# Attention tokens ordered by residue modulo four, and the value copies shared between ScalarE and VectorE

### What does this kernel compute?

```python
# dilated attention of one layer, per group (window, dilation) in ((128,1), (512,4), (2048,16))
def dilated_mixer(x, k_sh, v_sh, cos, sin, norm_g, w_q, q_norm_g, w_o):
    Bn, Sn, _ = x.shape
    h = rms_norm(x, norm_g)
    q = (h @ w_q).reshape(Bn, Sn, N_GROUPS, HEADS_PER_GROUP, ATT_HEAD)
    q = apply_rope(rms_norm(q, q_norm_g[:, None, :]), cos, sin)
    outs, lses = [], []
    for gi, (window, dilation) in enumerate(DILATED_GROUPS):
        o, l = dilated_window_attention(q[:, :, gi], k_sh[:, :, gi], v_sh[:, :, gi], window, dilation)
        outs.append(o)
        lses.append(l)
    alpha = jax.nn.softmax(jnp.stack(lses), axis=0)
    o = jnp.einsum('gbsh,gbshd->bshd', alpha, jnp.stack(outs))
    return o.reshape(Bn, Sn, O_WIDTH).astype(x.dtype) @ w_o
```

### What does the change do?

The 256 tokens of the attention are ordered by residue modulo four: tile r holds residue 2r in partitions 0 to 63 and residue 2r + 1 in partitions 64 to 127. Masks, rotary tables, row roots and all copies between token order and tile order follow. For groups 1 and 2 only the two 64 x 64 blocks of the same residue are scored, both written to the same 64 columns in the two partition halves, so a query tile and head has 384 columns of scores instead of 512. Mask, exponent, normalising, turning (3 blocks instead of 4) and the copy of the turned weights work on 384 columns. So that turned weights and values meet in the same partitions, the values of group 1 must stand in partitions 0 to 63 and those of group 2 in 64 to 127, for each residue: the blocks that keep their partition half are copied by ScalarE in two instructions, and two blocks of 64 x 128 that change halves by VectorE (`move_v`), which waits for ScalarE's copy. `move_v(0)` stands in VectorE's program between `norm_rotate(1, 0)` and `norm_rotate(1, 1)` (in the first pass ahead of `half_lo(p + 1, 0)`), `move_v(1)` behind `norm_rotate(1, 1)`. TensorE's first projection of the next pair into bank r also waits for `move_v(r)`.

```diff
@@ -54,18 +54,21 @@
     out["levels"] = np.concatenate([m[:, 0:HD] + m[:, HD:P] for m in lev[:LEVELS - 1]], 1)
     out["eye2"] = np.concatenate([(p % HD == f[:, 0:HD])], 1).astype(np.float32)
     for r in range(RT):
-        t = 2 * p + r
+        t = 4 * (p % HD) + 2 * r + p // HD
         parts = []
         for g, (window, dil) in enumerate(GROUPS):
-            s = np.concatenate([2 * f + c for c in (range(RT) if g == 0 else [r])], 1)
+            if g == 0:
+                s = np.concatenate([4 * (f % HD) + 2 * c + f // HD for c in range(RT)], 1)
+            else:
+                s = 4 * f[:, 0:HD] + 2 * r + p // HD
             ok = (t >= s) & ((t - s) % dil == 0) & (t - s <= window)
             parts.append(np.where(ok, 0.0, NEG).astype(np.float32))
         out[f"mask{r}"] = np.concatenate(parts, 1)
     inv = (10000.0 ** (-np.arange(0, HD, 2, dtype=np.float32) / HD)).astype(np.float32)
     ang = np.arange(T, dtype=np.float32)[:, None] * inv[None, :]
     cos, sin = np.cos(ang).astype(np.float32), np.sin(ang).astype(np.float32)
-    c = np.concatenate([cos, cos], 1).reshape(P, RT, HD).transpose(1, 0, 2)
-    s = np.concatenate([-sin, sin], 1).reshape(P, RT, HD).transpose(1, 0, 2)
+    c = np.concatenate([cos, cos], 1).reshape(HD, RT, 2, HD).transpose(1, 2, 0, 3).reshape(RT, P, HD)
+    s = np.concatenate([-sin, sin], 1).reshape(HD, RT, 2, HD).transpose(1, 2, 0, 3).reshape(RT, P, HD)
     out["cos"] = np.concatenate([c[r] for r in range(RT)], 1)
     out["sin"] = np.concatenate([s[r] for r in range(RT)], 1)
     return out
@@ -294,20 +297,24 @@
         UNITS, RAWS = 6, 3
         EARLY_PIECES = {2: 0, 3: 1, 4: 2, 5: 3}
         wpj = ctx.enter_context(nc.sbuf_tensor("wpj", [P, 2, 2, HALF], F32R))
-        pr, pT = (pr0, pr1), (pT0, pT1)
+        NS = T + P
+        pr, pT = ([v[:, :, 0:NS] for v in pair] for pair in ((pr0, pr1), (pT0, pT1)))
         OUT_BANKS = (0, 1, 3, 2)
         KEY_BANKS, QUERY_BANKS = (6, 2, 7, 3), (4, 5, 6, 7)
         SUMS, JOIN_TURNS = ((0, 0), (0, 1), (1, 0), (1, 1)), ((0, 0), (1, 0), (0, 1), (1, 1))
         root_of = [small[:, 16 + r:17 + r] for r in range(RT)]
-        SCORES = ((bank[2], bank[7]), (bank[3], bank[5]))
+        SCORES = [[bank[b][:, 0:NS] for b in pair] for pair in ((2, 7), (3, 5))]
         OUT = (bank[4][:, 0:P], bank[6][:, 0:P])
-        BLOCKS = [[(0, 0), (0, 1), (1, r), (2, r)] for r in range(RT)]
-
-        def by_parity(part, j, r):
-            return part[:, 4 * j:4 * j + 4, :].rearrange("p k (c h a) -> p k c h a", c=2, h=2)[:, :, :, r, :]
-
-        def of_parity(b):
-            return bank[b].rearrange("p (q a c) -> p q c a", q=4, c=2)
+        RES = 2 * RT
+
+        def by_residue(part, j, r):
+            return part[:, 4 * j:4 * j + 4, :].rearrange("p k (c h a) -> p k c h a", c=RES, h=RT)[:, :, :, r, :]
+
+        def of_residue(b):
+            return bank[b].rearrange("p (q a c) -> p q c a", q=4, c=RES)
+        def tokens_of(v, r):
+            return v.rearrange("p (i c) -> p c i", c=RES)[:, 2 * r:2 * r + 2, :]
+
         QK = ((bank[2], bank[7]), (bank[3], bank[5]))
         rawh = [ring[:, i * HALF:(i + 1) * HALF] for i in range(RAWS)]
         asm = gsm
@@ -912,10 +919,12 @@
             def turn_roots():
                 pe.wait_ge(S("pool_rs"), 3 * RT)
                 pe.wait_ge(S("dve_aturned"), 4)
-                pick = ident.rearrange("p (t c) -> p c t", c=2)
+                pick = ident.rearrange("p (t c) -> p c t", c=RES)
                 for r in range(RT):
-                    for row in range(RT):
-                        m = mm(bank[2][row * HD:(row + 1) * HD, r:r + 1], pick[:, r, :], small[:, 4 + row:5 + row])
+                    for e in range(2):
+                        for row in range(RT):
+                            at = e * HD + row * (HD // RT)
+                            m = mm(bank[2][at:at + HD // RT, r:r + 1], pick[:, 2 * r + e, :], small[:, 4 + row:5 + row])
                 m.then_inc(S("pe_lora"), 1)
 
             turn_keys(0)
@@ -960,6 +969,7 @@
                                 pe.wait_ge(S("act_raw"), p * 4 + (2 * what - 1 + r))
                             elif b is not None:
                                 pe.wait_ge(S("act_Vs"), b * 2 + (r + 1))
+                                pe.wait_ge(S("dve_Vs"), b * 2 + (r + 1))
                         for k in range(KT // 2):
                             for sh in range(2):
                                 mm(bank[r][:, 0:384], src[:, sh, h * (KT // 2) + k, r * P:(r + 1) * P],
@@ -987,40 +997,45 @@
                         m = pe.transpose(QK[w][r][:, g * P:(g + 1) * P], akr[:, 2 * w + r, g * P:(g + 1) * P], ident)
                     m.then_inc(S("pe_qkT"), 1)
 
-                def scores(r):
-                    if r == 0:
-                        pe.wait_ge(S("act_qkT"), b * 4 + 4)
-                        if b > 0:
-                            pe.wait_ge(S("dve_oT"), b * 2)
-                    for g in range(NG):
-                        keys, at = (slice(0, T), 0) if g == 0 else (slice(r * P, (r + 1) * P), (g + 1) * P)
-                        n = keys.stop - keys.start
-                        for h in range(2):
-                            hp = slice(h * HD, (h + 1) * HD)
-                            m = mm(SCORES[r][h][:, at:at + n], qTt[hp, g, r * P:(r + 1) * P], kTt[hp, g, keys])
-                            if g == NG - 1:
-                                m.then_inc(S("pe_s"), 1)
+                def scores():
+                    pe.wait_ge(S("act_qkT"), b * 4 + 4)
+                    if b > 0:
+                        pe.wait_ge(S("dve_oT"), b * 2)
+                    for r in range(RT):
+                        for h, hp in enumerate(BLK):
+                            mm(SCORES[r][h][:, 0:T], qTt[hp, 0, r * P:(r + 1) * P], kTt[hp, 0, :])
+                    for r in range(RT):
+                        for g in range(1, NG):
+                            for e in range(2):
+                                same = slice(r * P + e * HD, r * P + (e + 1) * HD)
+                                for h, hp in enumerate(BLK):
+                                    m = mm(SCORES[r][h][BLK[e], T + (g - 1) * HD:T + g * HD], qTt[hp, g, same], kTt[hp, g, same])
+                                    if g == NG - 1 and e == 1:
+                                        m.then_inc(S("pe_s"), 1)
 
                 def turn_p(r):
                     for h in range(2):
                         pe.wait_ge(S("dve_pn"), b * 4 + (2 * r + h + 1))
-                        for j in range(4):
+                        for j in range(3):
                             m = pe.transpose(SCORES[r][h][:, j * P:(j + 1) * P], pr[r][:, h, j * P:(j + 1) * P], ident)
                         m.then_inc(S("pe_pT"), 1)
 
                 def weigh(r):
                     pe.wait_ge(S("act_pT"), b * 4 + (2 * r + 2))
-                    for j, (g, s) in enumerate(BLOCKS[r]):
-                        for h in range(2):
-                            m = mm(OUT[r][h * HD:(h + 1) * HD, :], Vs[s][:, g * P + h * HD:g * P + (h + 1) * HD],
-                                   pT[r][:, h, j * P:(j + 1) * P], j == 0, j == 3)
+                    for s in range(RT):
+                        for h, hp in enumerate(BLK):
+                            mm(OUT[r][hp, :], Vs[s][:, h * HD:(h + 1) * HD], pT[r][:, h, s * P:(s + 1) * P], s == 0, False)
+                    for e in range(2):
+                        for h, hp in enumerate(BLK):
+                            m = mm(OUT[r][hp, BLK[e]], Vs[r][:, (1 + e) * P + h * HD:(1 + e) * P + (h + 1) * HD],
+                                   pT[r][:, h, T + e * HD:T + (e + 1) * HD], False, e == 1)
                     m.then_inc(S("pe_o2"), 1)
 
                 A, B = p is not None, b is not None
                 if not A:
-                    scores(0)
-                    scores(1)
+                    scores()
                     pe.wait_ge(S("act_Vs"), 2 * KT)
+                    pe.wait_ge(S("dve_Vs"), 2 * KT)
                     pe.wait_ge(S("dve_oT"), 2 * (KT - 1))
                     product_out(0, 0, range(KT - 1))
                     turn_p(0)
@@ -1039,7 +1054,7 @@
                     product_out(1, 1, range(KT))
                     return
                 project_half(0)
-                if B: scores(0); scores(1)
+                if B: scores()
                 project_half(1)
                 project_half(2)
                 if B: turn_p(0)
@@ -1331,7 +1346,7 @@
                 for i in tiles:
                     act.wait_ge(S("pe_turned"), n0 + i + 1)
                     r, j = (JOIN_TURNS if n0 == 8 else SUMS)[i]
-                    A(by_parity(parts[:, 0], j, r), of_parity(banks[2 * r + j]), ACT.Copy).then_inc(S("act_aturned"), 1)
+                    A(by_residue(parts[:, 0], j, r), of_residue(banks[2 * r + j]), ACT.Copy).then_inc(S("act_aturned"), 1)
 
             half_hi(0, 1, False)
             def copy_raw(p, w, r):
```

(27 more changed lines are left out.)

### What does the profiler show before the change?

One profiled execution on the slowest core, in us unless ns is written; L12 is line 12 of the kernel. 1 busy time (PEld: TensorE's weight loads), 2 busy tenths in 40 slices (PEclk: granted clock), 3 DMA queues, 4 the chain that ended last, 5 costly groups with the idle time before them and its releaser, 6 DMA issues.

```text
span 948.5 us, 17912 instructions
## 1 busy us (share of the span) xinstructions
PE 934.9 (99%) x6856; PEld 827.8 (87%) x6856; DVE 687.8 (73%) x1278; ACT 468.0 (49%) x734; POOL 100.6 (11%) x78
## 2 busy tenths in 40 slices
PE   9999999999999999999999999999999999999998
PEld 7779789798879888888899999999998798888887
DVE  7886876858656766666698789888878666666665
ACT  4533434423334544444467566656656544444442
POOL 0111100101011000000041133113222000000000
PEclk9999999999999999999999999999999999999999
DMA  9411212302316676667379545544553246666661
GB/s 297 155 59 46 89 59 89 100 5 76 109 40 185 183 213 182 182 192 222 104 211 295 146 130 149 147 142 133 168 155 111 66 132 203 199 194 179 192 184 47
DMA packets 195241, 136.89 MB, mean 144 GB/s; under 512 B 7390, under 2 KB 186078, under 8 KB 195052
## 3 DMA queue, kind: packets, MB, share of 16 engines
q1 hardware_dynamic: 194892, 135.84, 48.4%
q10 hardware_dynamic: 288, 0.20, 0.1%
HBM read 134.96 MB, written 1.05 MB: 143 GB/s over the span
## 4 chain that ended last, share of the span: by engine, by line
PE 90%; DVE 7%; ACT 2%; issue 1%; POOL 0%; DVEq 0%; ACTq 0%
PE bank L476 51%; PE wide L476 35%; DVE work L1431 3%; PE wide L1008 1%; PE bank L1008 1%; DVE work L1725 1%; ACT work L1063 1%; PE bank L987 1%; ACT L1063 1%; DVE work L1434 1%; DVE x L1431 1%; PE wide L987 0%; PE bank L499 0%; POOL gsm L2020 0%; DVE work L1739 0%
## 5 line engine op out<-in xcount | busy, mean ns | idle before, releaser
L476 PE MATMUL bank<-wpj,hkq 128*128 128x384 f32 x1152 | 215.0, 339 | 1.1 <-issue 0.3
L476 PEld LDWEIGHTS bank<-wpj,hkq 128*128 128x128 f32 x1152 | 197.6, 188 | 6.2 <-issue 5.4
L476 PE MATMUL wide<-hsp,wsp 128*128 128x256 f32 (+2 forms) x1120 | 193.4, 329 | 0.0
L476 PEld LDWEIGHTS wide<-hsp,wsp 128*128 128x128 f32 x1120 | 172.4, 190 | 23.0 <-DVE hsp L1431 0.6
L1431 DVE TENSOR_TENSOR wsp<-ring,wsp 128x1024 fp32r<-128x1024 f32 (+1 forms) x88 | 150.7, 1752 | 4.2 <-ACT wsp L1063 4.2
L1063 ACT ACTIVATE wsp<-ring 128x1024 fp32r<-128x1024 f32 (+1 forms) x88 | 130.3, 1485 | 23.2 <-PE wide L476 12.0
L2020 POOL TENSOR_TENSOR gsm<-gsm,mhalf 128x6 f32<-128x6 f32 (+1 forms) x40 | 72.6, 1847 | 274.2 <-DVE gsm L1938 181.9
L476 PE MATMUL bank<-wsp,asp 128*128 128x512 f32 x396 | 98.1, 392 | 0.0
L1431 DVE TENSOR_TENSOR wpj<-ring,wpj 128x1536 fp32r<-128x1536 f32 x48 | 84.2, 1753 | 13.3 <-ACT wpj L1063 13.3
L476 PEld LDWEIGHTS bank<-wsp,asp 128*128 128x128 f32 x396 | 71.7, 189 | 13.1
L1063 ACT ACTIVATE rows<-wide 128x256 f32<-128x256 f32 x66 | 25.3, 383 | 116.3 <-PE wide L476 116.1
(11 more groups left out here) (277 smaller groups left out, 1330.0 us busy)
## 6 DMA issues: line engine op xcount, KB each, us to landing
ring<-in_f_w_gu SPq DMA_DIRECT2D x88, 512.0 KB, 6.0
ring<-in_w_kv SPq DMA_DIRECT2D x96, 256.0 KB, 3.4
ring<-in_f_w_down SPq DMA_DIRECT2D x44, 512.0 KB, 3.7
ring<-in_b_w_q SPq DMA_DIRECT2D x48, 256.0 KB, 3.4
wmix<-in_a_w_k SPq DMA_DIRECT2D x4, 1024.0 KB, 5.2
wmix<-in_a_w_r SPq DMA_DIRECT2D x4, 1024.0 KB, 5.1
wmix<-in_a_w_v SPq DMA_DIRECT2D x4, 1024.0 KB, 5.8
wmix<-in_a_w_o SPq DMA_DIRECT2D x4, 1024.0 KB, 5.0
```

The lines of the kernel that those rows point to most:

```text
L476: return pe.matmul(o, a, b, start=start, stop=stop)
```

### How fast was the old version?

| what | value |
|---|---|
| median of 3 runs | 948.75 us (948.29 to 949.27) |
| the profiled execution | 950.24 us, its span 948.5 us |
| busy over the span: TensorE / VectorE / ScalarE / GpSimd | 99% / 73% / 49% / 11% |
| TensorE's granted clock | 0.998 of full speed |
| attention passes from 514 to 738 us: busy TensorE / VectorE / ScalarE | 222.8 / 188.8 / 147.1 us of 224 |
| ScalarE, PSUM to SBUF: 128x384 scaled by a column (`Vs`) / 128x256 plain (`rows`) | 582 / 383 ns mean |
| VectorE, PSUM to SBUF: 128x128 (`oT_lo`), two of them | 283 ns mean, 0.48 us together |

### What happened to the run time?

New time over old: 1.0073, so slower.

The changed kernel takes 956.24 us (median of 4 runs, 955.64 to 956.75) against 949.01 us (948.29 to 950.13): ratio 1.0073, 95% interval 1.0058 to 1.0087. It is 7.2 us slower. Its profiled execution took 956.68 us, with a span of 955.0 us against 948.5.

The account below looks back on a forecast made before the run. TensorE, busy 222.8 of 224 us, was taken to bound the attention. Work saved of 5.2 us against 9.3 us of new waits gave +4.1, less a little for the last softmax: 952.3 us, between 948.0 and 955.0.

Parts of the forecast that it names:

- the direction: Whole kernel: slower, at 952.3 us; chances 0.72 slower, 0.15 within 0.2%, 0.13 faster.
- the waits as its reason: TensorE in the attention: new waits of 7 us over passes 1 to 7 and 2.3 us after the first, together +9.3.
- the sum: Whole kernel: -5.2 us of work and +9.3 us of waits make +4.1, less a little for the last pair's softmax.
- wait at the start of pass 1: After the first pass: `half_lo(1, 0)` and the rotation stand between the moves, so TensorE waits an estimated 2.3 us more.
- waits in passes 1 to 6: Turning behind `norm_rotate(1, 1)`, which `move_v(0)` delays: 1.0 us of new TensorE idle time in each pass.
- waits around the last pass: Pass 7: the same 1.0 us of new TensorE idle time behind the delayed rotation.
- work saved on TensorE: Attention, turning, weighing and scores together: -0.65 us per pair of heads, -5.2 us over eight.
- The two moves: VectorE, ahead of the rotation: two moves of about 0.2 us, bringing VectorE to 595.75 and the rotation to 598.0.
- The scores' 64-column records: Scores: sixteen records of 128 columns become 32 of 64, 0.95 to 1.15 us, so +0.2 per pair.
- Weighing: Weighing products: sixteen of 32 records get 64 columns, at 36 ns instead of 59, so -0.37 us per pair.
- turning: Transposes of weights: four of eight fall away at 0.12 us each, -0.47 us per pair.
- The way to a faster kernel: 64-column records at 30 ns, short moves and split copies, stall 0.5 us per pass: -7.5 + 5.0, 946.2 us; faster 0.13.

### Why was the prediction wrong: the direction held, the clock was left out?

**Main cause.** The changed kernel takes 956.24 us instead of 949.01 because the moves of values between partition halves went into VectorE's queue: the first stands ahead of a rotation that TensorE waits for in each of seven passes, and in the first pass the second comes 3.0 us too late for TensorE. That makes about 12 us of new waits on TensorE against about 8.5 us of work saved, and behind the longest waits TensorE's clock mostly falls to 1.2 GHz, which costs 1.5 to 1.8 us each time in the profile. With ScalarE making all the copies and the layout left as it is, the kernel took 943.3 us; with the moves put behind the rotation from the second pass on, 948.9 us.

**The direction, and the waits as its reason: right.** The prediction gave 952.3 us (948.0 to 955.0) and expected TensorE to wait in passes 1 to 7 for the rotation behind the first move, `move_v(0)`, and after the first pass for the second, `move_v(1)`. Both waits are in the profile, seven times and once.

**The step that failed: the sum counted durations and waits at full clock.** It had no term for what an idle TensorE does to its clock. In the profile after, TensorE stands still for 3.0 us at the start of pass 1, and the granted clock is 0.59 and 0.56 in the next two stretches of 2 us; it falls again to 0.61 and 0.53 behind the waits of 1.32 and 0.99 us at the start of the last pass. The first costs 1.8 us (from the turned keys to the turned queries of the first pass it takes 11.00 us, less the 6.20 of before and the wait of 3.0), the second 1.54 us (from the last scores to the last weighing, 13.36 us against 11.82 with those waits filled). With the first wait filled by products that nothing reads, the clock stayed at 1.00 behind it; with the last waits filled too, it was 1.000 in all five runs, whose median is 952.9 us, 0.66 us of it the fillings' own. In a run with only the first wait filled and a mean clock of 1.000, the kernel took 952.2 us: near 952, the prediction's place, is where the changed kernel lies at full clock. The 4 us from there to 956.2 are two or three stretches of low clock, seen in the mean clock of its four runs (0.994 twice, 0.996 twice). One of the three in the profile is not behind a wait, and the profile before had one of that kind too. The kernel before stood at 1.000 in each of the 29 runs that were timed beside the experiments.

The page "TensorE: Matmul & The Clock Gate" of the Trainium skill (Part 1, What's actually happening) says that "the default state is throttled, and activity releases the throttle". This case's trace agrees: 0.59 and 0.56 behind 3.0 us without work, 1.00 where the same wait was filled.

**The other terms had the wrong size, and cancelled by luck.** The waits came to 12.0 us instead of 9.3, the work saved to 8.5 instead of 5.2, so that at full clock the sum was right although neither part was.

| term | forecast | measured |
|---|---|---|
| wait at the start of pass 1 | 2.3 | 3.0 |
| waits in passes 1 to 6 | 6.0 | 7.3, from six passes 0.81 us longer together than before though 1.09 us of work fell away in each |
| waits around the last pass | 1.0 | 1.7, from the last of these steps, 0.61 us longer though the same 1.09 fell away |
| work saved on TensorE | -5.2 | -8.5: seven times 1.09, and 0.9 from the last scores to the last weighing at full clock |
| clock | 0 | 1.8 + 1.5 |

- The two moves were put at 0.4 us and take 0.71. The rotation came 1.5 us late, and TensorE's second part of the turning began 1.2 us late.
- In the last pass the later rotation also made VectorE's low part of the attention's output (`out_lo`) late: TensorE waits 0.99 us for it in front of the scores. The forecast had no wait there.
- The scores' 64-column records were put at 36 ns each. 32 of them take 0.63 us (607.93 to 608.56), 20 ns each; products that follow each other go to the four quarters of the array by turns. So the scores save 0.27 us per pass (1.69 instead of 1.96) where 0.2 us more had been forecast. Weighing saves 0.41 us (1.49 instead of 1.90; forecast 0.37) and turning 0.46 (0.57 instead of 0.80, twice, from the start of the row to the start of the next; forecast 0.47).

**The way to a faster kernel** that the prediction named was faster 64-column records and short moves, with 946.2 us. Half of it came: the records of the scores were faster than assumed, the moves longer.

**What stays open.** In the profiled execution after the change, the clock was also at 0.50 from 138.1 to 141.5 us (0.77 and 0.81 in the two stretches of 4 us around it), in the first layer, which the change does not touch and where TensorE was busy; the profiled execution before had such a place from 258.2 to 261.7 us. Both begin about 1 us behind some 2.3 us of 64x64 products, work that fills a quarter of the array at a time. These come in some runs and not in others, and nothing here shows what sets them off. How often a wait brings the clock down was not settled either. With the two moves behind the rotation from the second pass on, the wait of 3.0 us stays, and the mean clock of ten runs went from 1.000 (two runs) to 0.994 (three); the one that was profiled had 6.8 us of low clock behind that wait instead of 3.4. With only the wait of 3.0 us overfilled, nothing was done about the waits of 1.32 and 0.99 us, and no run of five had low clock. So how many stretches the four runs of the changed kernel drew is partly chance; it was not timed again beside the experiments.

### What carries over to other kernels?

When work moves to an engine that has room, look where in that engine's order it lands and what stands behind it: two moves of 0.35 us on an engine that is busy 73% of the time held up the rotation by 1.5 us, as they also had to wait for another engine's copy. Where TensorE is busy 99% of the time, count each microsecond of new wait in full, and where a wait leaves it idle for some microseconds, add the low clock that may follow (1.5 to 1.8 us each in the profile here). Compare runs by their mean granted clock before reading a difference of a few microseconds: one kernel's ten runs spread over 5.7 us here, in four groups 1.6 us apart.

### What did the runs show of the hardware that was not expected?

- A float32 record takes less time when those beside it lie elsewhere in the array. With 128 columns it takes 110 ns with 128 x 128 weights (44 in 4.83 us) and 59 ns where the records go by turns to two column halves (weighing before the change, 32 in 1.90 us). With 64 columns it takes 36 ns by turns in two 64 x 64 quarters (first layer, 48 in 1.72 us) and 20 ns by turns in all four (scores, 32 in 0.63 us). No run changes the place alone. The Trainium skill says in "TensorEngine Tiling (Array Packing)", Key Properties, that tiles work independently and can run in parallel; the 20 ns agree.
- The clock also fell behind two waits of 1.32 and 0.99 us that lay close together, with little work between them (0.61 and 0.53 in the next stretches), and in another execution stayed at 1.00 behind the same two. It fell behind one wait of 1.93 us and stayed at 1.00 behind one of 2.21 us, in two other variants of the kernel.
- ScalarE's and VectorE's copies may write to the other partition half than they read: a move of 64 x 128 from PSUM takes 350 ns on VectorE, and ScalarE's four copies of a tile (two of 64 x 256, two of 64 x 128) 1.70 us.
